# Stick-breaking attention: the triangular product as two fp32r products of a split softplus

## The edit

The softplus of a unit is split by VectorE into a high part, rounded to fp32r, and a low part, the difference. The triangle, exact in fp32r, is copied once to an fp32r tile. The one fp32 product per bank of PSUM becomes two fp32r products, one with the high part and one with the low. The low part is written over the capped scores of the same unit, and TensorE now waits for it. The tile of squares, used by GpSimd and VectorE for the other heads, has one buffer where it had two.

```diff
-        soft = sb("sb_soft", [P, DEPTH, T])
+        soft, sp_lo = split_in_place(nc, ctx, "sb_soft", [P, DEPTH, T])
         sp_sb = sb("sb_p", [P, 2, T])
+        sp_hi = sb("sb_p_hi", [P, 2, T], F32R)
+        tri = sb("sb_tri", [P, P], F32R)
-        square = sb("sb_square", [P, 2, D - H * HD])
+        square = sb("sb_square", [P, D - H * HD])
...
                 def log_weights(u):
                     h, j = units[u]
-                    pe.wait_ge(p_ready, u + 1)
+                    pe.wait_ge(split_ready, u + 1)
                     for a, b in banks(j):
-                        nc.tensor.matmul(z[:, u % DEPTH, a:b], k.neg_tri[:], sp_sb[:, u % 2, a:b], start=False,
-                                         stop=False, skip_group_check=True)
+                        for part in (sp_hi[:, u % 2, a:b], sp_lo[:, u % DEPTH, a:b]):
+                            nc.tensor.matmul(z[:, u % DEPTH, a:b], tri[:], part, start=False,
+                                             stop=False, skip_group_check=True)
...
+                nc.vector.tensor_copy(tri[:], k.neg_tri[:]).then_inc(tri_ready, 1)
...
                     nc.vector.tensor_tensor(sp_sb[:, u % 2, j * P:(j + 1) * P], sp_sb[:, u % 2, j * P:(j + 1) * P],
                                             k.sb_near[:], ALU.mult).then_inc(p_ready, 1)
+                    dve.wait_ge(p_ready, u + 1)
+                    at = slice(j * P, T)
+                    nc.vector.tensor_copy(sp_hi[:, u % 2, at], sp_sb[:, u % 2, at]).then_inc(split_high, 1)
+                    dve.wait_ge(split_high, u + 1)
+                    nc.vector.tensor_tensor(sp_lo[:, u % DEPTH, at], sp_sb[:, u % 2, at], sp_hi[:, u % 2, at].bitcast(F32),
+                                            ALU.subtract).then_inc(split_ready, 1)
...
                 def squares(m):
-                    if m >= 2:
-                        pool.wait_ge(summed, m - 1)
-                    nc.gpsimd.tensor_tensor(square[:, m % 2], o[:, m, REST], o[:, m, REST],
+                    if m >= 1:
+                        pool.wait_ge(summed, m)
+                    nc.gpsimd.tensor_tensor(square[:], o[:, m, REST], o[:, m, REST],
                                             ALU.mult).then_inc(squared, 1)
```

More of the change, by code:

```diff
@@ L625, in stick_breaking @@
         q_scaled, z_ready, capped, e_ready, l_ready, p_ready, run_ready, logw_ready, w_ready, pv_done, o_out, vec, \
-            squared, summed, rooted, rstd_ready, head_summed, head_rooted, scaled, eps_ready = \
+            squared, summed, rooted, rstd_ready, head_summed, head_rooted, scaled, eps_ready, split_ready, split_high, tri_ready = \
             map(sem, ("q_scaled", "z_ready", "capped", "e_ready", "l_ready", "p_ready", "run_ready", "logw_ready",
                       "w_ready", "pv_done", "o_out", "sb_vec", "sb_squared", "sb_summed", "sb_rooted", "sb_rstd_ready",
-                      "sb_head_summed", "sb_head_rooted", "sb_scaled", "sb_eps_ready"))
+                      "sb_head_summed", "sb_head_rooted", "sb_scaled", "sb_eps_ready", "sb_split_ready", "sb_split_high",
+                      "sb_tri_ready"))
         with nc.Block(no_gpsimd_drain=True) as block:
@@ L671, in values @@
                     mm.then_inc(pv_done, 1)
+                pe.wait_ge(tri_ready, 1)
                 pe.wait_ge(q_scaled, 1)
@@ L721, in sum_rest @@
                     dve.wait_ge(squared, m + 1)
-                    part = square[:, m % 2]
+                    part = square
                     nc.vector.tensor_reduce(ssq[:, m, H:2 * H], part[:, 0:H * HD].rearrange("p (g c) -> p g c", g=H),
```

## The computation

```python
z = jnp.einsum('bthd,bshd->bhts', q[:, q0:q1], k[:, :q1], preferred_element_type=F32) * scale
mask = s_pos < t_pos
log_keep = jnp.where(mask, jax.nn.log_sigmoid(-z), 0.0)
log_surv = lax.cumsum(log_keep, axis=3, reverse=True) - log_keep
w = jnp.where(mask, jnp.exp(jax.nn.log_sigmoid(z) + log_surv), 0.0)
outs.append(jnp.einsum('bhts,bshd->bthd', w.astype(v.dtype), v[:, :q1]))
```

## Where the time went without the edit

| | before |
|---|---|
| time, median of 3 | 3233.14 us |
| profiled execution | 3234.06 us, its span 3232.2 us |
| stick-breaking's matmuls | 488.9 to 637.7 us of the span |
| TensorE busy, 480 to 645 us | 150.1 us |
| VectorE busy, same stretch | 82.7 us |
| ScalarE busy, same stretch | 73.7 us |
| GpSimd busy, same stretch | 74.8 us |

### Profiler output for the unedited kernel

How to read it: one execution, slowest core, us unless ns; L and a number is a source line. 1 busy time by engine, 2 the same in 40 slices (tenths; PEclk the granted TensorE clock), 3 DMA queues, 4 the chain that set the end, 5 groups by cost and what they waited for, 6 DMA issues and landing times.

```text
span 3232.2 us, 49462 instructions
## 1 busy us (share of the span) xinstructions
PE 3092.9 (96%) x14956; PEld 2551.0 (79%) x14956; DVE 2465.4 (76%) x5195; ACT 1666.1 (52%) x2204; POOL 1551.7 (48%) x1329
## 2 busy tenths in 40 slices
PE   6999879997999999999999899999999999999996
PEld 3799765586888887888888788888888888888885
DVE  4631465463588888666666599999999999999999
ACT  3110034432333333444444577777777777777775
POOL 2000224413433333333333577777777777777773
PEclk7999868998999999999999999999999999999998
DMA  5620000022332323444554799999999999999997
GB/s 198 221 82 27 4 14 27 5 106 78 111 105 90 114 78 112 166 162 168 202 178 159 277 320 312 319 316 325 318 319 314 311 318 310 317 308 317 314 312 254
DMA packets 325800, 645.40 MB, mean 200 GB/s; under 512 B 169265, under 2 KB 170689, under 8 KB 322753
## 3 DMA queue, kind: packets, MB, share of 16 engines
q1 hardware_dynamic: 233280, 337.63, 31.6%
q0 software_dynamic: 91264, 272.96, 24.5%
q10 hardware_dynamic: 1152, 33.55, 2.5%
HBM read 568.52 MB, written 75.50 MB: 199 GB/s over the span
## 4 chain that ended last, share of the span: by engine, by line
PE 57%; DVE 1%; DMA 1%; issue 1%; ACT 0%; ACTq 0%; SPq 0%; DVEq 0%
PE ex_y L2139 16%; PE ex_dots L2129 14%; PE ga_dots L1467 8%; PE ex_dots L2132 7%; PE ex_held L2139 5%; PE ga_dots L1471 4%; PE gm_prod L1926 4%; DMA px_v<-peer_v_dram 0%; DMA act_scratch<-ga_act 0%; DVE total L2316 0%; DVE total L2263 0%; DMA ex_g<-gate_scratch 0%; ACT ex_prod L2180 0%; DVE px_ulo L1517 0%; DVE ex_vlo L2220 0%
## 5 line engine op out<-in xcount | busy, mean ns | idle before, releaser
L2180 ACT ACTIVATE ex_prod<-ex_ring,ex_present 128x512 f32<-128x512 f32 x1024 | 694.4, 687 | 288.3 <-DVE total L2263 284.3
L2263 DVE TENSOR_TENSOR total<-total,ex_prod 128x512 f32<-128x512 f32 x1016 | 670.5, 681 | 22.1 <-ACT ex_prod L2180 22.1
L2099 POOL DMA_INDIRECT ex_ring<-peer_v_dram,sp_row x512 | 523.9, 1023 | 195.6 <-issue 126.5
L2094 POOL DMA_INDIRECT ex_pick<-act_scratch,sp_place x512 | 511.4, 999 | 176.7 <-issue 155.9
L1457 POOL TENSOR_TENSOR px_ulo<-px_u,px_uhi 128x1024 fp32r<-128x1024 f32 x128 | 309.6, 2421 | 550.4 <-ACT px_uhi L1451 550.3
L2129 PE MATMUL ex_dots<-h_hi_b,px_uhi 128*128 128x512 f32 x1024 | 399.5, 390 | 5.8 <-PEq L1884 4.1
L2129 PE MATMUL ex_dots<-h_lo_b,px_uhi 128*128 128x512 f32 x1024 | 399.1, 390 | 0.0
L1984 DVE TENSOR_SCALAR gm_b_hot<-gm_iota,second_T,gate_T 128x128 f32<-128x128 f32 x512 | 258.5, 574 | 169.3 <-PE gm_prod L1926 166.9
L2139 PE MATMUL ex_y<-ex_vhi,ex_whi 128*128 128x512 f32 x768 | 299.9, 391 | 4.6 <-DVE total L2230 2.3
L2139 PE MATMUL ex_y<-ex_vlo,ex_whi 128*128 128x512 f32 x768 | 299.5, 390 | 0.0
L2139 PE MATMUL ex_y<-ex_vhi,ex_wlo 128*128 128x512 f32 x768 | 299.4, 390 | 0.0
(11 more groups left out here) (299 smaller groups left out, 6399.0 us busy)
## 6 DMA issues: line engine op xcount, KB each, us to landing
px_u<-peer_u_dram SPq DMA_DIRECT2D x256, 512.0 KB, 4.8
px_v<-peer_v_dram SPq DMA_DIRECT2D x128, 512.0 KB, 8.1
gate_scratch<-gm_out ACTq DMA_DIRECT2D x8, 4096.0 KB, 12.2
ex_g<-gate_scratch SPq DMA_DIRECT2D x128, 256.0 KB
act_scratch<-ga_act SPq DMA_DIRECT2D x72, 256.0 KB, 2.1
w_in_raw<-w_ada_dram SPq DMA_DIRECT2D x64, 256.0 KB, 4.0
act_scratch<-ra_act SPq DMA_DIRECT2D x56, 256.0 KB, 2.2
w_ada_half<-w_ada_dram SPq DMA_DIRECT2D x4, 2048.0 KB, 13.9
```

The lines of the kernel that those rows point to most:

```text
L2094: nc.gpsimd.indirect_dma_start(weights[:, i:i + 1], None, places, bass.IndirectOffsetOnAxis(ap=picks[:, i:i + 1], axis=0)).then_inc(pick_i ...
L2099: nc.gpsimd.indirect_dma_start(ring[:, i], None, rows, bass.IndirectOffsetOnAxis(ap=which[:, RING * s + i:RING * s + i + 1], axis=0)).then ...
L2180: nc.scalar.activation(prod[:, h], ring[:, i, h * HALF:(h + 1) * HALF], ACT.Copy, scale=present[:, b, i:i + 1]).then_inc(prod_ready, 1)
L2263: nc.vector.tensor_tensor(total[:, t, at], total[:, t, at], prod[:, h], ALU.add).then_inc(row_added, 1)
```

## Timing with the edit

New time over old: 1.0101, so slower.

| | before | changed |
|---|---|---|
| time, median | 3232.85 us (3227.99 to 3234.97) | 3266.09 us (3258.68 to 3269.02) |
| ratio to before, 95% interval | | 1.0101 (1.0088 to 1.0114) |
| span of the profiled execution | 3232.2 us | 3269.3 us |
| stick-breaking: first score matmul to first matmul of the output projection | 488.9 to 643.9 us: 155.0 us | 489.1 to 678.6 us: 189.5 us |

The kernel is slower by about 33 us. The stage alone is 34.5 us longer, so the whole difference of the spans (37.1 us) but 2.6 us lies in it.

What follows compares the result with a forecast made beforehand. Beside a nearly full TensorE, VectorE's serial loop with ScalarE was to lengthen: 37 to 48 us added, about half absorbed by 33 us of waits, plus about 10 us collisions, less some 12 us from TensorE: about 18 us longer, 3251 us (3234 to 3274).

Steps and rivals of the forecast that it cites:

- VectorE gains 37 to 48 us of work in its loop: Stick-breaking stage, VectorE-ScalarE loop: subtraction adds 24 us and copy 13 to 24 us, neither hidden behind ScalarE.
- Half of VectorE's 33 us of waits for TensorE absorb it: Stick-breaking stage: VectorE's present 33 us of waits for TensorE absorb about half of the 37 to 48 us added.
- TensorE gives 12 us back: Triangular product: two fp32r products, 0.45 us against 0.86 us, save up to 15 us, some 12 us where TensorE leads.
- 10 us of collisions with GpSimd: Copy and subtraction touch SBUF just when GpSimd starts on the same tile: 5 to 15 us estimated, about 10 us summed.
- The sum: about 18 us longer: Whole stage: VectorE's additions less absorbed waits, plus collisions, less TensorE's saving; all of it reaches the end, 3251 us.
- the forecast range: Whole kernel's time: 3234 to 3274 us around the predicted 3251 us.
- The way to the other side: TensorE stays the limit in wide units, VectorE's additions fall into its waits, most of 15 us kept: 3222 us; faster 0.12.

## Afterwards

### Why the prediction was right in direction, and its sum 15 us short

**Main cause: the copy and the subtraction on VectorE, in a loop with no overlap.** For each unit (128 keys against 128 to 1024 queries) VectorE caps the scores, ScalarE takes Exp and Ln, VectorE takes maximum and mask, and only then caps the next unit. The change puts two VectorE operations there, the rounding copy and the subtraction, 15.4 and 24.7 us in total. Kept with TensorE's side of the change but without those two, the kernel took 3229.8 us against 3233.6 us before: the loss of 33 us is gone. Added to the kernel with its fp32 product and with nothing reading their result, they alone made it 22.5 us slower (3253.4 against 3230.9 us; this run also had the single buffer of squares, which by itself changed nothing, 3233.6 us). With the subtraction left out, 17.5 us of loss remained.

**A second part: TensorE's clock.** The stage's mean granted clock fell from 0.94 to 0.79 of 2.4 GHz. A part of this is its start, at 1.2 GHz for 19 us where it was 12.5 us. Between 509 and 670 us it went down to 1.2 GHz seven times, for 4 to 14.5 us each, every time during a wait for VectorE of 1.03 to 3.25 us or within 1 us after it. Two useless products ahead of each of the 16 widest units (32.8 us of TensorE's busy time in all), which fill these waits, left three such stretches of about 4 us each between 511 and 660 us and made the changed kernel 9.5 us faster (3256.6 against 3266.1 us). Since the fillers themselves take time, the lower clock cost at least about as much as they won; how far above it the cost lies stays open.

Point by point:

- *VectorE gains 37 to 48 us of work in its loop.* Right: 40.1 us for the two operations, 42.9 us for the stage. The copy runs at the cheap end of its bounds, 694 ns for 1024 columns against 1226 ns for the subtraction. The Trainium skill, "VectorE: DVE Perf Modes", section "What auto-detection actually checks", says that an operation with one source, source and destination in SBUF, can run in a two-fold mode and a two-source one in fp32 cannot; these two durations agree.
- *Half of VectorE's 33 us of waits for TensorE absorb it.* This step failed in its size. The waits fell only to 22.2 us, so 11 us were absorbed, not 16 to 17. Of those 22.2 us, 10.5 us stand before the caps of 256 columns, whose scores TensorE writes behind its work on the unit of 1024; before the change it was 10.8 us. With the fillers holding TensorE's clock up these fell to 6.5 us and all of them to 14.0 us, and with TensorE not waiting for the split all fell to 10.6 us. This points to TensorE's lateness there as what kept them long. The books of VectorE account for nearly all of the stage: 42.9 us more work, 11.0 us less waiting for TensorE and 1.0 us less for Ln give 31 us of the 34.5 us.
- *TensorE gives 12 us back.* This step failed outright; it counted columns at full clock. The triangular product itself kept TensorE 8.3 us less busy (40.8 to 32.5 us), but the other matmuls, which nobody had changed, became slower at the lower clock: those of the running sum rose from 30.1 to 41.2 us, and the whole stage's from 145.3 to 159.9 us. Even without the split the time fell by only about 4 us, an amount whose interval includes zero. With the split in place, the fp32 product was no slower than the two fp32r products (3263.7 against 3266.1 us).
- *10 us of collisions with GpSimd.* The collisions are there but elsewhere. The two new operations hardly suffered; the mask before them rose from 11.5 to 15.9 us, and GpSimd's running sum (its copy and its addition) from 35.2 to 48.4 us. But with the single buffer of squares alone, without the split, the mask already took 15.3 us and the kernel no longer than before, so 3.8 of the mask's 4.4 us came with the buffer; GpSimd's running sum stayed at 35.4 us there, so its rise came with the split. No wait of TensorE for the running sum stands in the profile of the changed kernel, and what the slower running sum cost in the end was not isolated. The Trainium skill, "SBUF — State Buffer", section "SBUF: two separate sides", describes an exclusive lock on a port pair that GpSimd shares with VectorE's two-source operations; a mask of 1.14 us where the median before was 0.29 us, started during a GpSimd addition and ended 0.14 us after it, agrees.
- *The sum: about 18 us longer.* The working did not give that. Its own terms are 37 to 48 us, less about 16.5, plus 10, less 12: 18.5 us at the lowest and 24 us in the middle. So 6 of the missing 15 us are a slip of the sum, which took the low end of its first term. The rest are the two failed steps, 5.5 us too much absorbed and 12 us given back that did not come, less the collisions, priced at 10 us where VectorE's remaining growth is 2.8 us. The measured time fell into the forecast range, 40 us wide, since the cause and the direction were right and the overpriced collisions made up for a part of the rest.
- *The way to the other side: the additions fall into VectorE's waits and most of 15 us is kept.* It did not happen, and without the split there were not 15 us to keep.

### What to carry to other kernels

An engine that is busy 94% of a stage (TensorE here, 145.3 of 155.0 us) need not be the one to relieve: look for a second loop that passes through other engines with nothing overlapping, and add up its terms before putting work into it. Cheaper matmuls were worth their column count here only at an unchanged clock; after waits of 1.03 to 3.25 us for the feeding engine the clock fell, and the matmuls that remained took back what was saved. If a split must be made, an engine with slack is the place to look at first. ScalarE here waited 75.7 us for VectorE's cap and could perhaps take the rounding copy, which was not tried.

### What the runs showed of the hardware

In the changed kernel TensorE's clock went down after single waits of 1.69 and 3.25 us (520 to 532 us), and again where the longest wait was 1.03 us and TensorE had been busy 3.13 of the 4 us before:

```profile
544.00:548.00 4.00, 3.13 (x14) 2.06 (x14) 2.54 (x6) 3.07 (x5) 1.55 (x3) 1.00 0.00 0
548.00:552.00 4.00, 3.54 (x9) 2.52 (x10) 3.93 (x7) 3.63 (x6) 1.26 (x1) 0.66 0.02 4
```

Once down it stayed there for 4 to 14.5 us, even while TensorE was busy without a gap (552 to 556 us: 4.00 us of 4, clock 0.50). The Trainium skill, "TensorE: Matmul & The Clock Gate", section "HAM oscillation — how this bites in real kernels", describes a clock that falls back again and again in a loop, with waits for DMA in place of VectorE. The repeated fall agrees with it; the waits here, 1.03 to 3.25 us, are for the most part shorter than the 3 to 5 us that it names. A useless matmul can thus be worth more than the time it takes: 32.8 us of them won 9.5 us.

The stage's start shows something that no step above reckons with. All eight kernels enter it at 0.50. In the profiles of the four that keep the fp32 product the clock rose to 1.00 some 12 to 13 us after the first score matmul; in those of the four with fp32r products it took 19 us (the changed kernel), 26 us (no split), 26 us (no subtraction) and 27 us (with fillers), with TensorE busy 4.00 of each 4 us in the stretches just before the rise in both kinds. Each is one profile, and what delays the rise was not tried. By an estimate from these figures, the 13.5 us more at half speed in the kernel without the split are worth about 7 us, which would account for most of the saving that it did not show.
